# A two-layer hybrid decoder step: down projections over four blocks of 264 tokens, and squares summed as high and low parts

**Trace summary.** How to read it: one execution, slowest core, us unless ns; L and a number is a source line. 1 busy time by engine, 2 the same in 40 slices (tenths; PEclk the granted TensorE clock), 3 DMA queues, 4 the chain that set the end, 5 groups by cost and what they waited for, 6 DMA issues and landing times.

```text
span 2450.9 us, 47327 instructions
## 1 busy us (share of the span) xinstructions
PE 2378.5 (97%) x17474; PEld 2277.5 (93%) x17474; DVE 1556.4 (64%) x2910; ACT 606.4 (25%) x1553; POOL 1271.1 (52%) x1446
## 2 busy tenths in 40 slices
PE   7999999999999999999999999999999999999997
PEld 7977889999999999999999788899899999999996
DVE  6768554587666556556767775527856666665567
ACT  4046642411111101101320666414111111110112
POOL 4311112267777777777623021133777777777772
PEclk9999999999999999999999999899999999999998
DMA  4201102111111111111131011121111111111111
GB/s 182 86 21 35 36 29 88 35 61 53 43 51 51 47 41 40 48 46 43 55 129 38 11 42 36 63 62 44 52 44 43 51 51 43 51 51 47 37 45 72
DMA packets 64527, 128.90 MB, mean 53 GB/s; under 512 B 6209, under 2 KB 23809, under 8 KB 63617
## 3 DMA queue, kind: packets, MB, share of 16 engines
q1 hardware_dynamic: 55696, 110.78, 13.9%
q10 hardware_dynamic: 8720, 16.62, 1.9%
HBM read 116.04 MB, written 13.37 MB: 53 GB/s over the span
## 4 chain that ended last, share of the span: by engine, by line
PE 89%; DVE 6%; ACT 2%; issue 2%; DMA 1%; POOL 1%; DVEq 0%; ACTq 0%
PE acc L1004 7%; PE acc L1005 6%; PE acc L1006 6%; PE acc L1059 4%; PE acc L1061 4%; PE acc L1062 4%; PE pair_b L1062 2%; PE pair_b L1059 2%; PE pair_b L1061 2%; PE pair_a L1062 2%; PE pair_a L1059 2%; PE pair_a L1061 2%; PE acc L1084 2%; PE acc L1086 2%; PE acc L1085 2%
## 5 line engine op out<-in xcount | busy, mean ns | idle before, releaser
L888 POOL TENSOR_TENSOR w_hi<-w_raw,const 128x32 fp32r<-128x32 f32 x66 | 24.8, 376 | 771.6 <-DMA w_raw<-units 763.5
L1004 PE MATMUL acc<-h_hi,w_hi 128*128 128x384 f32 (+1 forms) x976 | 326.9, 335 | 21.3 <-POOL w_lo L892 12.8
L1005 PE MATMUL acc<-h_lo,w_hi 128*128 128x384 f32 (+1 forms) x976 | 317.3, 325 | 0.0
L1006 PE MATMUL acc<-h_hi,w_lo 128*128 128x384 f32 (+1 forms) x976 | 316.8, 325 | 0.0
L935 POOL TENSOR_TENSOR half_lo<-raw,half_hi 128x512 fp32r<-128x512 f32 x200 | 261.0, 1305 | 16.7
L1004 PEld LDWEIGHTS acc<-h_hi,w_hi 128*128 128x128 f32 x976 | 186.5, 191 | 35.0 <-POOL w_lo L892 12.8
L1059 PE MATMUL acc<-h_hi,half_hi 128*128 128x264 f32 x640 | 184.4, 288 | 8.8 <-ACT s_v L1409 8.8
L1005 PEld LDWEIGHTS acc<-h_lo,w_hi 128*128 128x128 f32 x976 | 186.7, 191 | 0.6
L1006 PEld LDWEIGHTS acc<-h_hi,w_lo 128*128 128x128 f32 x976 | 186.3, 191 | 0.0
L1061 PE MATMUL acc<-h_lo,half_hi 128*128 128x264 f32 x640 | 184.5, 288 | 0.0
L1062 PE MATMUL acc<-h_hi,half_lo 128*128 128x264 f32 x640 | 183.8, 287 | 0.0
(11 more groups left out here) (358 smaller groups left out, 7716.3 us busy)
## 6 DMA issues: line engine op xcount, KB each, us to landing
raw<-units SPq DMA_DIRECT2D x240, 256.0 KB, 2.7
w_raw<-units SPq DMA_DIRECT2D x66, 512.0 KB, 3.5
park<-x ACTq DMA_DIRECT2D x2, 2112.0 KB, 6.4
x<-park ACTq DMA_DIRECT2D x2, 2112.0 KB, 8.6
y_t<-x SPq DMA_DIRECT2D x4, 768.0 KB, 3.5
rope<-tables SPq DMA_DIRECT2D x2, 1056.0 KB, 8.2
s<-state_in ACTq DMA_DIRECT2D x4, 512.0 KB, 4.6
state_s<-s SPq DMA_DIRECT2D x2, 1024.0 KB, 7.0
```

The lines of the kernel that those rows point to most:

```text
L1004: nc.tensor.matmul(out, wh, hi, start=first, stop=False)
L1005: nc.tensor.matmul(out, wh, lo, start=False, stop=False)
L1006: return nc.tensor.matmul(out, wl, hi, start=False, stop=last)
```

**Old kernel.**

| what | value |
|---|---|
| time before, median of 3 (lowest, highest) | 2455.32 us (2452.97, 2456.24) |
| the profiled execution's own time | 2453.02 us |
| its span | 2450.9 us |
| mean granted clock of TensorE | 0.989 |
| TensorE matmul (PE) busy | 2378.5 us, 97% |
| TensorE weight load (PEld) busy | 2277.5 us, 93% |
| VectorE (DVE) busy | 1556.4 us, 64% |
| GpSimd (POOL) busy | 1271.1 us, 52% |
| ScalarE (ACT) busy | 606.4 us, 25% |
| TensorE's share of the chain that ended last | 89% |

**Computes.**

```python
def _layer(x, ...):
    ...
    o, S = _gla(q, k, v, g, S0)                       # chunk by chunk
    o = _rmsnorm(o, gla_norm) * jax.nn.silu(gg)       # mean of squares over each head's 128 values
    ...
    x = x + jnp.concatenate([o_gla, o_swa], axis=-1) @ w_o
    h = _rmsnorm(x, norm_ffn)
    x = x + (jax.nn.silu(h @ w_gate) * (h @ w_up)) @ w_down
```

**Patch.** The loop's down products go over four blocks of 264 tokens, in the order in which the hidden values are made, in 32 groups instead of 24; each block waits for its own hidden values only. The last pair keeps the three tiles. GpSimd's waits for free weight buffers (`slot_free`) keep their constants of -24 and -12 groups before the end of a pair. In linear attention, ScalarE squares a chunk and copies the squares as fp32r, VectorE subtracts to get the low part, and TensorE sums both with two fp32r matmuls against ones in fp32r; the samples' squares stay as they were. The output products of a chunk are reordered: those with the values for both pairs of heads come first, then those with the state. Some small buffers move.

```diff
-S_GROUPS = GU_GROUPS + KC * NTT
+BLOCKS = [(1, 0), (1, 1), (0, 0), (0, 1)]
+S_DOWNS = KC * len(BLOCKS)
+S_GROUPS = GU_GROUPS + S_DOWNS
+LAST_GROUPS = GU_GROUPS + KC * NTT
+DOWN_COLS = COLS + tuple((HT * half + PART * s, HT * half + PART * (s + 1)) for half, s in BLOCKS)
...
-S_FREES = [u + 3 for u in S_USED]
+S_FREES = [u + S_DOWNS // 8 for u in S_USED]
...
-    return [("s_down", l, i, j, tt, d, 4 * NTT * j + 4 * n + d)
-            for j in range(2) for n, tt in enumerate(S_TILES) for d in range(4)]
+    return [("s_down", l, i, j, NTT + n, d, S_DOWNS // 2 * j + 4 * n + d)
+            for j in range(2) for n in range(len(BLOCKS)) for d in range(4)]
...
+        if c > 0:
+            steps.append(("gla_low", l, c - 1))
         steps += decays(c + 1)
...
             def s_down(l, i, j, tt, d, g):
...
-                s_hid(pe, hid_ready, l, i, S_HID - 2 if tt == NTT - 1 else S_HID)
+                s_hid(pe, hid_ready, l, i, S_HID - {NTT - 1: 2, NTT: 3, NTT + 1: 2, NTT + 2: 1}.get(tt, 0))
...
-                a, z = COLS[tt]
+                a, z = DOWN_COLS[tt]
...
                     for p in range(PAIRS):
                         for h in range(2):
                             hd = 2 * p + h
                             last = nc.tensor.matmul(out_bank(h)[:, p, :], vo[:, c, hd, :], asb[:, c % 2, hd, :],
-                                                    start=True, stop=c == 0)
-                        if c > 0:
+                                                    start=p == 0, stop=c == 0 and p == PAIRS - 1,
+                                                    skip_group_check=True)
+                    if c > 0:
+                        for p in range(PAIRS):
                             for h in range(2):
                                 r = slice(64 * h, 64 * h + 64)
                                 last = nc.tensor.matmul(out_bank(h)[:, p, :], st[r, p, :], qh[r, c % 2, p, :],
-                                                        start=False, stop=True)
+                                                        start=False, stop=p == PAIRS - 1, skip_group_check=True)
...
-                    pe.wait_ge(gn_square, GLA * l + c + 1)
-                    nc.tensor.matmul(bank(s)[:, 0:GH * w], c_("ones"), gsq[:, 0:GH * w],
-                                     start=True, stop=True).then_inc(acc_full[l], 1)
+                    if c < NCH:
+                        pe.wait_ge(gn_low, NCH * l + c + 1)
+                        nc.tensor.matmul(bank(s)[:, 0:GH * w], ones_r[:], gsq_hi[:], start=True, stop=False)
+                        last = nc.tensor.matmul(bank(s)[:, 0:GH * w], ones_r[:], gsq_lo[:], start=False, stop=True)
...
-                    nc.scalar.activation(sq3, vo[:, c, :, :] if c < NCH else o_s[:],
-                                         ACT.Square).then_inc(gn_square, 1)
+                    if c < NCH:
+                        link(nc.scalar.activation(sq3, vo[:, c, :, :], ACT.Square))
+                        nc.scalar.activation(gsq_hi[:], gsq[:], ACT.Copy).then_inc(gn_high, 1)
...
+                elif s[0] == "gla_low":
+                    _, l, c = s
+                    dve.wait_ge(gn_high, NCH * l + c + 1)
+                    nc.vector.tensor_tensor(gsq_lo[:], gsq[:], gsq_hi[:].bitcast(f32),
+                                            ALU.subtract).then_inc(gn_low, 1)
```

More of the change, by code:

```diff
@@ L339, in attention @@
         steps.append(("gla_state_sum", l, c))
-    steps += [("sample_scores", l), ("gla_square", l, NCH - 1), ("gla_scale", l, NCH - 2)] + z(*gate[9])
+    steps += [("sample_scores", l), ("gla_square", l, NCH - 1), ("gla_low", l, NCH - 1)]
+    steps += [("gla_scale", l, NCH - 2)] + z(*gate[9])
     steps += [("gla_stat", l, NCH - 1), ("gla_rstd", l, NCH - 1)] + take(*gate[9])
@@ L526, in trunk @@
     edec = at("edec", r_big, [P, 2, EDEC])
-    kdm = at("kdm", r_big + 4096, [NS, NB, PAIRS * P])
+    kdm = at("kdm", r_big + 1536, [NS, NB, PAIRS * P])
+    gsq_hi = at("gsq_hi", r_big + 9728, [P, GH * P], f32r)
+    ones_r = at("ones_r", r_big + 12032, [P, P], f32r)
     esam = at("esam", r_big, [P, 2, 2, NS])
@@ L540, in trunk @@
     gsq = at("gsq", r_rstd, [P, GH * P])
+    gsq_lo = at("gsq_lo", r_rstd, [P, GH * P], f32r)
     grstd = at("grstd", r_rstd + GH * P * 4, [P, GH * P])
@@ L549, in trunk @@
     asb = at("asb", region(2 * GH * P * 4), [P, 2, GH, P])
-    asam = at("asam", r_big + 2048, [NS, GH, NS])
-    qz = at("qz", r_big + 1024, [P, PAIRS, 2, NS])
+    asam = at("asam", r_big + 1024, [NS, GH, NS])
+    qz = at("qz", r_big + 512, [P, PAIRS, 2, NS])
     st = at("st", r_sum, [P, PAIRS, P])
@@ L657, in trunk @@
     gn_square = sem("gn_square")
+    gn_high = sem("gn_high")
+    gn_low = sem("gn_low")
     gn_rstd = sem("gn_rstd")
@@ L698, in width @@
     def width(tt):
-        return COLS[tt][1] - COLS[tt][0]
+        return DOWN_COLS[tt][1] - DOWN_COLS[tt][0]
     def cols(tt):
-        return slice(*COLS[tt])
+        return slice(*DOWN_COLS[tt])
     def bank(s):
@@ L813, in load @@
                 elif l > 0:
-                    n = {0: GU_GROUPS, 1: GU_GROUPS, 2: GU_GROUPS + KC * (NTT - 1) + 4, 3: S_GROUPS}[u]
+                    n = {0: GU_GROUPS, 1: GU_GROUPS, 2: GU_GROUPS + KC * (NTT - 1) + 4, 3: LAST_GROUPS}[u]
                     sp.wait_ge(acc_full[l - 1], LAST * S_GROUPS + s_groups(l - 1, n))
@@ L1307, in _ @@
                     w = P if c < NCH else NS
-                    pe.wait_ge(gn_square, GLA * l + c + 1)
-                    nc.tensor.matmul(bank(s)[:, 0:GH * w], c_("ones"), gsq[:, 0:GH * w],
-                                     start=True, stop=True).then_inc(acc_full[l], 1)
+                    if c < NCH:
+                        pe.wait_ge(gn_low, NCH * l + c + 1)
+                        nc.tensor.matmul(bank(s)[:, 0:GH * w], ones_r[:], gsq_hi[:], start=True, stop=False)
+                        last = nc.tensor.matmul(bank(s)[:, 0:GH * w], ones_r[:], gsq_lo[:], start=False, stop=True)
+                    else:
+                        pe.wait_ge(gn_square, l + 1)
+                        last = nc.tensor.matmul(bank(s)[:, 0:GH * w], c_("ones"), gsq[:, 0:GH * w],
+                                                start=True, stop=True)
+                    last.then_inc(acc_full[l], 1)
                 elif s[0] == "sample_scores":
@@ L1482, in _ @@
                     else:
-                        s_full(act, n // 2 - 1, LAST, GU_GROUPS - 1 if tt == 0 else S_GROUPS - 1)
+                        s_full(act, n // 2 - 1, LAST, GU_GROUPS - 1 if tt == 0 else LAST_GROUPS - 1)
                         b, used = s_down_bank(LAST, KC * S_TILES.index(tt) + k)
@@ L1661, in _ @@
                     sq3 = gsq[:, 0:GH * w].rearrange("p (h n) -> p h n", h=GH)
-                    nc.scalar.activation(sq3, vo[:, c, :, :] if c < NCH else o_s[:],
-                                         ACT.Square).then_inc(gn_square, 1)
+                    if c < NCH:
+                        link(nc.scalar.activation(sq3, vo[:, c, :, :], ACT.Square))
+                        nc.scalar.activation(gsq_hi[:], gsq[:], ACT.Copy).then_inc(gn_high, 1)
+                    else:
+                        nc.scalar.activation(sq3, o_s[:], ACT.Square).then_inc(gn_square, 1)
                 elif s[0] == "gla_rstd":
@@ L2037, in _ @@
                         dve.wait_ge(pt_full, SWA * (l + 1) - 1 + c)
+                        if c == 1:
+                            nc.vector.tensor_copy(ones_r[:], c_("ones"))
                     else:
```

**Outcome.** Change in run time: -2.9%.

| what | before | after |
|---|---|---|
| median (lowest, highest) | 2454.41 us (2452.97, 2456.24), 4 runs | 2383.68 us (2379.68, 2385.54), 4 runs |
| ratio after to before, 95% interval | | 0.9709, 0.9692 to 0.9726 |
| span of the profiled execution | 2450.9 us | 2383.3 us |
| one pair of the loop, from its first gate matmul to the next pair's | 67.57 us | 64.06 us |
| 18 such pairs | 1216.3 us | 1153.1 us |

The kernel is 70.7 us faster by the medians and 67.6 us by the spans. The pairs of the loop are read from the starts of TensorE's matmuls in the two traces; they are alike to 0.02 us. They hold 18 x 3.51 = 63.2 us of it, and the rest of the kernel 4.4 us. The forecast was 2401 us (2388 to 2418): the direction was right, and the gain was larger than the range allowed.

A forecast was written before the change was run, and what follows sets the result against it. TensorE, busy 97% of the span, was taken to bound the kernel, so distances between matmul starts decide. Savings of 35.6 + 10.5 + 6 + 1.5, some 54 us off 2455.3, gave 2401 us, range 2388 to 2418.

The forecast's parts named there:

- the waits: TensorE's waits for hidden values in the downs: of 11.8 us, about 10.5 us should go.
- the spacing: Loop's downs: 96 matmuls every 0.1225 us make a half 11.76 us, 0.99 us less; 36 halves save about 35.6 us.
- The 32 shorter adds: VectorE's adds in the downs, 32 shorter ones for 24, still fit under TensorE.
- The price named for a slower kernel: GpSimd's later start, 5.9 us a pair, reaches TensorE in full: 106 us, about 2508 us; slower given 0.03.
- The sum of squares: Linear attention: a chunk's sum holds TensorE about 0.46 us instead of 0.95; sixteen chunks save about 8 us.
- The reordered output products: Linear attention's output products in a new order: 1.5 us saved, an estimate.
- the longer chain: Linear attention's squares over ScalarE and VectorE: may give back 2 us where the gate's tile is short.

**Why the prediction was wrong: the gain was larger than forecast.**

**The main cause is the loop's downs: two things there, 63.2 us of the 67.6 between the spans.** With the four blocks alone, linear attention as before, the kernel took 2387.5 us where it took 2453.9, and a pair of the loop took 64.06 us, as with both changes. The 63.2 us divide into about 41.6 from the closer spacing of the matmuls and about 21.6 from waits that went. The forecast's terms come to 53.6 us; of the 14 that it missed by the spans, the waits are 11 and the spacing 6, and the rest of the kernel gave 3 less than forecast.

**The spacing: right in its mechanism, 6 us too small.** The forecast had 35.6 us, from 264-column matmuls every 0.1225 us in place of three tiles of which the split one spends 0.112 us on every matmul of 144 or 240 columns. The new downs run every 0.1208 us (192 in 23.19 us). The forecast took its distance from the first five groups of gate products; 0.0017 us over 192 matmuls and 18 pairs is the 6 us. That it is the narrow matmuls that lost time was tested apart: with thirds of 352 tokens, where the split tile gives only 176 columns a matmul, those too came every 0.112 us, and the kernel took 2450.65 us, 0.1% under before (in that total its wider matmuls, 0.6 us a pair more, and a shorter wait, 0.6 to 0.8 less, cancel). A line through the wider ones (0.121 at 264, 0.1335 at 288, 0.173 at 384) would have 0.084 us at 176. The Trainium skill (TensorE: Matmul & The Clock Gate, LDWEIGHTS (loading the stationary operand)) gives the load of 128 weight columns as 128 / 1.2 ns, 107 ns; the spacing here, with a weight load for every matmul, agrees to about 5%. No run here tests whether the weight load is what sets the 0.112 us.

**The waits: the step that failed.** The forecast read the waits for hidden values off the list of waits, 11.8 us, and let about 10.5 of them go. They all went, and they were worth 21.6: the term was priced at half its size. The timeline of TensorE in the kernel before, the first matmul of the downs and that of the fifth group:

```profile
993.18 0.28 PE L1062 MATMUL pair_b<-t_hi,half_lo 128*128 128x264 f32 x1
993.62 0.40 PE L1084 MATMUL acc<-h_hi,half_hi 128*128 128x288 f32 x1 [0.15 <-DVE h_lo L1838]
993.85 0.30 PE L1085 MATMUL acc<-h_lo,half_hi 128*128 128x288 f32 x1
...
996.79 0.29 PE L1086 MATMUL pair_a<-h_hi,half_lo 128*128 128x288 f32 x1
997.59 0.44 PE L1084 MATMUL pair_a<-h_hi,half_hi 128*128 128x384 f32 x1 [0.51 <-DVE h_lo L1838]
997.87 0.34 PE L1085 MATMUL pair_a<-h_lo,half_hi 128*128 128x384 f32 x1
```

A wait is listed from the end that the trace gives to the last matmul, 0.28 us after its start, while the next would have started 0.12 us after it; and the distance behind a wait is 0.10 us too long as well. So 0.15 us listed cost 0.32 + 0.10, and 0.51 listed cost 0.67 + 0.11: 1.2 us a pair where 0.66 are listed, 21.6 us in 18 pairs. The Trainium skill (Perfetto Trace Analysis, Tensor Engine Instruction (MATMUL, LD_WEIGHTS)) says that the end of a matmul in a profile is estimated from its size and not observed; the trace fits that, as matmuls that start 0.12 us apart are shown 0.28 us long. Giving each block its own wait is not what removed most of it: with the old waits put back on the four blocks, the kernel took 2392.2 us, 8.5 more, 8.3 of it at a pair's first down group. The wait at the fifth group went by two changes. The first half of the tokens is now wanted after eight groups of 0.72 us, 5.8 us into the downs, and not after four of 0.80, 3.2 us; and VectorE has it ready 2.7 us into the downs, and not 3.8. The later need is enough: with thirds of 352 tokens VectorE was as late as before (3.85 us), the half was wanted 4 us into the downs, and the wait was between nothing and about 0.2 us. By the traces' times the earlier values would be enough too, as 2.7 us is before 3.2; no run has them alone.

**VectorE and GpSimd: right that nothing is lost, but a help was not seen.** The 32 shorter adds still fit (0.43 us every 0.72), and no matmul of the loop waits for GpSimd. The price named for a slower kernel, 106 us for GpSimd's later start, did not come due. The forecast had that later start only as a danger. The timelines of VectorE and GpSimd show the last two subtractions that make a pair's hidden values, in the kernel before (downs from 993.62) and after (downs from 968.78):

```profile
994.45 1.29 POOL L935 TENSOR_TENSOR half_lo<-raw,half_hi 128x512 fp32r<-128x512 f32 x1
995.03 2.43 DVE L1838 TENSOR_TENSOR h_lo<-s_tmp,h_hi 128x264 fp32r<-128x264 f32 x2
995.70 1.47 POOL L914 TENSOR_TENSOR s_w<-raw,raw 128x512 f32<-128x512 f32 x1
...
970.50 1.01 DVE L1864 TENSOR_TENSOR h_lo<-s_tmp,h_hi 128x264 fp32r<-128x264 f32 x2
...
974.82 0.26 POOL L945 TENSOR_TENSOR half_hi<-raw,const 128x32 fp32r<-128x32 f32 x1 [7.64 <-PE pair_b L1100]
```

Beside GpSimd's work the two took 2.43 us, and with GpSimd idle they take 1.01. If the overlap is the reason, which no run tests by itself, the wait at the fifth group came from GpSimd's early start as well as from the order of the tiles.

**Linear attention: 7.5 us forecast, 3.8 measured by the medians, give or take a few us; one saving was put too high, the other and the loss too low.** The sum of squares went from 0.95 to 0.55 us, 0.40 where 0.49 was forecast (the forecast's own scaling, from 0.1225 us for 264 columns, makes two matmuls of 512 take 0.475 us and not the 0.46 it used). The reordered output products, put at 1.5 us in all, went from 2.12 to 1.73 us a chunk, some 5.5 us. Fourteen chunks, seven a layer, of 0.8 us make 11.2. Against that stood 2 us for the longer chain. The loss came at the end of the stage: the last chunk's low part stood in VectorE's queue behind the samples' eight masked copies. The timelines of VectorE and of TensorE in the kernel after, first layer:

```profile
335.81 4.61 DVE L2170 TENSOR_SCALAR kdm<-kdn,const 32x256 f32<-32x256 f32 x8 [0.51 <-ACT kdn L1709]
340.35 0.67 DVE L2108 TENSOR_TENSOR gsq_lo<-gsq,gsq_hi 128x512 fp32r<-128x512 f32 x1
...
339.24 0.34 PE L1020 MATMUL acc<-h_hi,w_lo 128*128 128x384 f32 x1
341.17 0.47 PE L1327 MATMUL acc<-gsq_hi,ones_r 128*128 128x512 f32 x1 [1.59 <-DVE gsq_lo L2108]
```

The idle time listed is 1.6 us in each layer; by the distances of starts (1.93 us here and 1.99 in the second layer, where 0.17 is usual) the two waits cost 3.6 us. The samples' products right behind, 3.60 and 5.55 us before, took 5.19 and 6.85 at lower granted clocks (0.68 and 0.50, where 1.00 and 0.63 had been). With the low part made ahead of the copies the kernel took 2375.4 us, 8.3 less than the change as made, and 12.1 less than with the downs alone. Of the 8.3 the two waits are 3.6; the samples' products, 3.59 and 3.67 us there, are 4.8 less, at clocks of 1.00 and 0.98. Whether the waits lowered the clock is not shown: with the downs alone, where none stands ahead, these products took 5.29 and 5.61 us at 0.66 and 0.62. The 11.2 saved less the 3.6 waited would be 7.6, beside the forecast's 7.5 only because its errors cancel; what takes it to 3.8, the clock and the scatter of the runs among it, was not taken apart.

**What to carry to other kernels.**

Where TensorE bounds a stage, cost it by the distance of matmul starts: a cut that leaves narrow matmuls (144 columns here) pays for wider ones, and the same columns in as many matmuls of one width (264) cost less. Price a wait by the distance of starts across it and just behind it, less the usual distance, and not by the idle time listed, which here was about half. When an engine off the critical path is to start later, look at what it now leaves undisturbed, and not only at what may wait for it. When a step is added to a chain that is hidden behind other work, look at the last turn of the loop, where the queue ahead of it is another one.

**What the runs showed of the hardware.**

A matmul of 128 x 128 weights in fp32r, each with its own weight load, followed the last one by 0.112 us at 144, 176 and 240 columns (the first and third taken together), and by its columns above that: 0.121 us at 264, 0.173 at 384.

Going between products of 128 rows and those of 64 rows costs about 0.2 us each time, 0.1 at the border and 0.1 right behind it. The timeline of TensorE in the kernel after, one chunk's output products:

```profile
281.55 0.39 PE L1311 MATMUL pair_b<-asb,vo 128*128 128x128 f32 x2
281.77 0.39 PE L1311 MATMUL single<-asb,vo 128*128 128x128 f32 x2
281.99 0.39 PE L1311 MATMUL pair_b<-asb,vo 128*128 128x128 f32 x2
282.31 0.37 PE L1318 MATMUL single<-qh,st 64*128 64x128 f32 x1
282.32 0.37 PE L1318 MATMUL pair_b<-qh,st 64*128 64x128 f32 x1
282.52 0.27 PE L1318 MATMUL single<-qh,st 64*128 64x128 f32 x1
282.53 0.27 PE L1318 MATMUL pair_b<-qh,st 64*128 64x128 f32 x1
282.63 0.27 PE L1318 MATMUL single<-qh,st 64*128 64x128 f32 x1
```

Within a kind the products come every 0.22 us, or every 0.11 for the two halves of 64 rows side by side; at the border 281.99 to 282.31 it is 0.32, and 0.21 for the first pair behind it. With two borders fewer, one of each direction, the chunk's products took 1.73 us for 2.12.

VectorE's subtraction of 264 columns took 0.42 to 0.44 us in all 80 cases of the kernel after in which no GpSimd operation ran at the same time, and 0.48 to 1.53 us in the 80 in which one did. That GpSimd is the reason rests on this overlap; no run moves GpSimd alone.

The granted clock of TensorE fell to its lower level (1.2 GHz) among the samples' 32 narrow products (8 columns each) or soon behind them, in both layers of every trace here. Where it fell differed: over these products it was 1.00 and 0.63 in the two layers of the kernel before, 0.66 and 0.62 with the downs alone, and 1.00 and 0.98 with the low part early, all three with no wait just ahead of them; behind the waits for the low part it was 0.68 and 0.50 (0.50 is the lower level throughout). A wait ahead is thus not needed for the low clock, and what decides where it falls stays open.
